# VectorE adds a matmul set's intermediate bank states straight from PSUM instead of from ScalarE's copies

## What was changed

ScalarE's three copies a set and their waits are gone. VectorE reads the three states from PSUM itself (`add_early`), and its adds now give `snap_ready`, on which TensorE waits. In a period the order of VectorE's work is rewritten: the first add stands ahead of the weight sums for the next set, the other two stand ahead of and behind the first low part of the next set, and in period 4 one operand's low part (5) stands ahead of the second add and another (6) ahead of the third.

```diff
@@ -1200,19 +1199,11 @@
                     copy(ring(wh_flat, part), set_source(slot, part))\
                         .then_inc(hi_ready if part == 3 else set_hi, 1)
 
-                def down_snapshot(q, i):
-
-                    g = ALL_SETS * k + SETS + q
-                    act.wait_ge(prod_done, 6 * g + (1, 3, 4)[i])
-                    act.wait_ge(out_ready, 3 * g - (2, 0, 1)[i])
-                    copy(snap[:, i, :], ps[:, 4 * (q % 2) + (0, 0, 2)[i], 0:HALF]).then_inc(snap_ready, 1)
-
                 def down_period(q):
 
                     g, ahead = ALL_SETS * k + SETS + q, q + 1 < DSETS
                     if q == 4:
                         hid_operand_hi(2, 5)
-                    down_snapshot(q, 0)
                     if q == 4:
                         hid_operand_hi(2, 6)
                     if q == 0:
@@ -1225,11 +1216,11 @@
                         hid_operand_hi(2, 4)
                     if q == 3:
                         hid_operand_hi(2, 1)
-                    down_snapshot(q, 1)
                     if q == 3:
                         act.wait_ge(xt_ready, 12 * k + 12)
+                        act.wait_ge(prod_done, 6 * g + 3)
                         hid_operand_hi(2, 2)
-                    down_snapshot(q, 2)
+                    act.wait_ge(prod_done, 6 * g + 4)
                     if ahead:
                         down_set_hi(q + 1, 1)
                     elif k == 0:
@@ -1745,20 +1736,21 @@
                     else:
                         dve.wait_ge(set_added, DSETS * k + q - 3)
 
-                def add_snap(q, i):
-
-                    dve.wait_ge(snap_ready, 3 * (ALL_SETS * k + SETS + q) + (1, 3, 2)[i])
+                def add_early(q, i):
+
+                    g, n = ALL_SETS * k + SETS + q, (0, 2, 1)[i]
+                    dve.wait_ge(prod_done, 6 * g + (1, 3, 4)[n])
                     wait_x_added(q)
-                    dve.scalar_tensor_tensor(out=x_part_of(q, i), in0=snap[:, (0, 2, 1)[i], :], scalar=0.25,
-                                             in1=x_part_of(q, i), op0=ALU.mult, op1=ALU.add)\
-                        .then_inc(snap_added, 1)
+                    dve.scalar_tensor_tensor(out=x_part_of(q, i), in0=ps[:, 4 * (q % 2) + (0, 0, 2)[n], 0:HALF],
+                                             scalar=0.25, in1=x_part_of(q, i), op0=ALU.mult, op1=ALU.add)\
+                        .then_inc(snap_ready, 1)
 
                 def add_bank(q, i):
 
                     g = ALL_SETS * k + SETS + q
                     if i < 3:
                         dve.wait_ge(prod_done, 6 * g + (2, 5, 6)[i])
-                        dve.wait_ge(snap_added, 3 * (DSETS * k + q) + (1, 3, 2)[i])
+                        dve.wait_ge(snap_ready, 3 * g + (1, 3, 2)[i])
                     else:
                         dve.wait_ge(unit_done, first + GU + REST + q + 1)
                         wait_x_added(q)
@@ -1769,17 +1761,21 @@
                 def down_period(q):
 
                     ahead = q + 1 < DSETS
+                    add_early(q, 0)
                     if ahead:
                         down_sums(q + 1)
-                    add_snap(q, 0)
                     add_bank(q, 0)
                     if q == 4:
                         hid_operand_lo(2, 5)
-                        hid_operand_lo(2, 6)
                     if q == 0:
                         hid_operand_lo(2, 0)
-                    if ahead and q != 4:
+                    add_early(q, 2)
+                    if ahead:
                         down_set_lo(q + 1, 0)
+                    if q == 4:
+                        hid_operand_lo(2, 6)
+                    add_early(q, 1)
+                    if ahead:
                         down_last_sum(q + 1)
                     if q == 1:
                         dve.wait_ge(xt_ready, 12 * k + 10)
@@ -1787,12 +1783,7 @@
                         token_sum(H_SOURCE[2][2], hid_quadrant(2, 1, 1), H_SOURCE[2][3])
                     if q == 3:
                         hid_operand_lo(2, 1)
-                    add_snap(q, 2)
-                    add_snap(q, 1)
                     add_bank(q, 1)
-                    if q == 4:
-                        down_set_lo(q + 1, 0)
-                        down_last_sum(q + 1)
                     if q == 0:
                         hid_operand_lo(2, 4)
                     if q == 3:
```

More of the change, by code:

```diff
@@ L226, in trunk @@
         rest_added = sem("rest_added")
-        snap_added = sem("snap_added")
         set_added = sem("set_added")
```

## The program it belongs to

```python
def swiglu(x, w_gate, w_up, w_down):
    return (jax.nn.silu(x @ w_gate) * (x @ w_up)) @ w_down
...
    x = x + 0.5 * swiglu(rmsnorm(x, ffn1_norm), ffn1_w_gate, ffn1_w_up, ffn1_w_down)
    h = rmsnorm(x, mix_norm)
    z = h @ w_in
    ...                                   # short convolution and sparse attention
    x = x + jnp.concatenate([conv_out, attn], axis=-1) @ w_out
    x = x + 0.5 * swiglu(rmsnorm(x, ffn2_norm), ffn2_w_gate, ffn2_w_up, ffn2_w_down)
```

## Where the time went without the edit

| what | value |
|---|---|
| time, median of 3 runs | 1173.44 us |
| the profiled execution: own time, span | 1175.17 us, 1173.4 us |
| busy over the span: TensorE, VectorE, ScalarE | 1161.1 us (99%), 921.2 us (79%), 522.2 us (45%) |
| the 8 down sets of k = 0, 337.0 to 435.6 us: TensorE, VectorE, ScalarE | 98.13, 91.63, 54.01 us of 98.60 |
| the 8 down sets of k = 1, 1072.3 to 1170.7 us: TensorE, VectorE, ScalarE | 97.79, 84.33, 44.05 us of 98.40 |
| VectorE adds from `snap` (L1752) | 48, 485 ns each |
| VectorE adds from a bank (L1765) | 64, 489 ns each |
| ScalarE copies to `snap` (L1049, all parts) | 156, 437 ns each |
| granted TensorE clock, in the down sets and as the mean | 1.00, 0.998 |

### Its profile

One profiled execution on the slowest core, in us unless ns is written; L12 is line 12 of the kernel. 1 busy time (PEld: TensorE's weight loads), 2 busy tenths in 40 slices (PEclk: granted clock), 3 DMA queues, 4 the chain that ended last, 5 costly groups with the idle time before them and its releaser, 6 DMA issues.

```text
span 1173.4 us, 20460 instructions
## 1 busy us (share of the span) xinstructions
PE 1161.1 (99%) x7800; PEld 1117.8 (95%) x7800; DVE 921.2 (79%) x1408; ACT 522.2 (45%) x791; POOL 62.6 (5%) x73
## 2 busy tenths in 40 slices
PE   8999999999999999999999999999999999999999
PEld 8999999999999999867999789999999999999998
DVE  5799777786989983358898864788977778798995
ACT  5254444444544553351223552534444544454452
POOL 0000000000000000003383000000000000000000
PEclk9999999999999999999999999999999999999999
DMA  7213222221243224211321023321222322224321
GB/s 259 73 37 108 72 75 103 71 92 68 99 154 108 73 89 137 72 37 37 144 73 37 1 66 96 136 74 37 101 80 71 107 71 83 78 99 153 106 95 69
DMA packets 21920, 103.98 MB, mean 89 GB/s; under 512 B 3296, under 2 KB 4960, under 8 KB 12384
## 3 DMA queue, kind: packets, MB, share of 16 engines
q1 hardware_dynamic: 20976, 99.28, 24.3%
q10 hardware_dynamic: 880, 3.82, 1.1%
HBM read 96.99 MB, written 6.10 MB: 88 GB/s over the span
## 4 chain that ended last, share of the span: by engine, by line
PE 86%; DVE 9%; issue 2%; ACT 2%; DMA 1%; ACTq 0%; DVEq 0%
PE ps L606 16%; PE ps L607 16%; PE ps L608 16%; PE ps L553 8%; PE ps L557 8%; PE ps L555 8%; PE ps L544 2%; PE ps L546 2%; PE ps L545 2%; PE ps L804 2%; PE ps L927 1%; PE ps L887 1%; PE ps L813 1%; DVE wl L1601 1%; ACT wh L1049 1%
## 5 line engine op out<-in xcount | busy, mean ns | idle before, releaser
L1049 ACT ACTIVATE wh<-raw 128x1024 fp32r<-128x1024 f32 (+3 forms) x204 | 202.2, 992 | 263.8 <-PE ps L608 146.2
L606 PE MATMUL ps<-xs,wh 128*128 128x320 f32 x976 | 301.7, 309 | 1.9 <-DVE wl L1601 1.9
L607 PE MATMUL ps<-xs,wh 128*128 128x320 f32 x976 | 301.5, 309 | 0.0
L608 PE MATMUL ps<-xs,wl 128*128 128x320 f32 x976 | 301.4, 309 | 0.0
L606 PEld LDWEIGHTS ps<-xs,wh 128*128 128x128 f32 x976 | 183.3, 188 | 2.4 <-DVE wl L1601 2.3
L608 PEld LDWEIGHTS ps<-xs,wl 128*128 128x128 f32 x976 | 183.3, 188 | 0.0
L607 PEld LDWEIGHTS ps<-xs,wh 128*128 128x128 f32 x976 | 183.3, 188 | 0.0
L553 PE MATMUL ps<-xh,wh 128*128 128x320 f32 x568 | 135.9, 320 | 0.8 <-DVE hid L2015 0.8
L557 PE MATMUL ps<-xh,wl 128*128 128x320 f32 x568 | 130.0, 310 | 0.0
L555 PE MATMUL ps<-xl,wh 128*128 128x320 f32 x568 | 129.8, 310 | 0.0
L1601 DVE TENSOR_TENSOR wl<-raw,wh 128x1024 fp32r<-128x1024 f32 (+1 forms) x108 | 112.6, 1042 | 18.9 <-ACT wh L1049 17.7
(11 more groups left out here) (265 smaller groups left out, 2103.3 us busy)
## 6 DMA issues: line engine op xcount, KB each, us to landing
raw<-gu SPq DMA_DIRECT2D x43, 1024.0 KB, 4.8
raw<-dn SPq DMA_DIRECT2D x16, 1024.0 KB, 5.0
raw<-dn SPq DMA_DIRECT2D x12, 512.0 KB, 3.7
raw<-wconv SPq DMA_DIRECT2D x6, 1024.0 KB, 4.9
raw<-wout SPq DMA_DIRECT2D x4, 1024.0 KB, 4.8
raw<-wtok SPq DMA_DIRECT2D x4, 840.0 KB, 4.4
x<-xt SPq DMA_DIRECT2D x8, 320.0 KB, 5.6
x_keep<-x SPq DMA_DIRECT2D x8, 320.0 KB, 2.2
```

The costliest lines, as they stand in the source:

```text
L606: pe.matmul(out, ah, bh, start=first, stop=False, skip_group_check=True)
L607: pe.matmul(out, ah, bl, start=False, stop=False, skip_group_check=True)
L608: return pe.matmul(out, al, bh, start=False, stop=last, skip_group_check=True)
L1049: return nc.scalar.activation(out, in_, ACT.Copy, scale=scale)
```

## Measured

Slower: a run takes 0.63% more time than it did.

The kernel became slower: 1181.51 us (median of 4, 1179.94 to 1181.63) against 1173.43 us (median of 4), a ratio of 1.0063 with a 95% interval of 1.0048 to 1.0078. In some executions of either kernel TensorE's granted clock falls to its lower level for a short stretch near the start (0.91 as the mean of 20 to 40 us), which costs about 1.7 us: three of the four runs of after and both profiled runs have it, the timed runs of before do not. The medians are therefore 1.7 us further apart than the change makes them. Like with like, the spans of the two profiled runs are 1179.8 and 1173.4 us, 6.4 us apart, and the one run of after without that stretch, 1179.94 us, is 6.5 us over the median of before.

The account below looks back on a forecast made before the run. TensorE sets the end, with VectorE's queue before its banks: 2.3 us a pass in set 4, 4.6 for both, plus 0.2 and 0.9 in sets 6 and 7, sum 5.7; forecast 1179.0 us, range 1176.3 to 1181.2.

Parts of the forecast that it names:

- the sum: Down sets, both passes: 4.6 us for set 4 plus late first adds of sets 6 and 7, 5.7 us slower.
- All that the change can win is 0.9 us: Down sets: TensorE's only two waits on VectorE's adds, one in set 4 of each pass, total 0.9 us.
- The first add ends at about 391.0, the second near 395.1, the third at 398.0: Set 4, first pass: VectorE's adds end late for products that could start at 390.0, 394.6 and 396.9 us.
- The three waits forecast for set 4: TensorE waits 1.0, 0.5 and 1.2 us for VectorE's three adds; net about 2.3 us a pass.
- the 0.5 lost before: Set 4: the 0.5 us a pass that the kernel before already lost, subtracted from the three new waits.
- the late first adds of sets 6 and 7 in the first pass: Extra splits and squares in periods 5 and 6 make these adds late by 0.2 and 0.9 us.
- The strongest other side: VectorE catches up in period 3, all adds meet their products, old 0.9 us goes: 1172.5 us; no separate chance given.

## Afterwards

### Why the prediction was right

The prediction said slower, 1179.0 us in a range of 1176.3 to 1181.2. The two profiled runs, each with a short stretch at TensorE's lower clock near the start, differ by 6.4 us, where the sum had 5.7; the ratio of 1.0063 makes 1180.8 us of the time before. The median of 1181.51 us stands a little above the range because three of its four runs had that stretch and the timed runs of before had not.

**The main cause** is VectorE's queue. VectorE, which in the kernel before was busy for 91.9 of the 99.7 us of the first pass's down sets, became the engine that frees TensorE's banks, with the freeing adds behind work that was not urgent: in period 4 behind two operand splits and a weight split, and at the start of periods 4, 6 and 7 behind the overrun of the period before. In set 4 of each pass TensorE then stood idle for 1.12, 0.25 and 0.94 us ahead of products 2, 4 and 5, and each time the add it waited for had ended 0.1 us earlier. That is 2.3 us net a pass, and 1.7 us more in sets 6 and 7 of the first pass, 6.4 us in all. It was shown by changing nothing but the order of VectorE's instructions. With the adds of period 4 ahead of its operand splits and that weight split back behind its bank add the excess fell from 6.4 to 3.2 us; with the first adds of sets 4, 6 and 7 moved into the period before as well the span came to 1.0 us over before, and with that of set 5 too the kernel took 1174.73 us against 1174.94, a ratio of 1.0002 (0.9993 to 1.0011), with every state still added by VectorE from PSUM and not one of the 48 copies back. So neither the release by VectorE nor its reads of PSUM cost time that can be seen here.

**"All that the change can win is 0.9 us"** was right in kind and a little low. ScalarE's copies gated TensorE in every set and delayed it in none: TensorE had two waits on VectorE in the down sets, one a pass, and nothing else to win back. Their 0.9 us is the listed idle time; with the restart (below) they cost 0.7 us each, 1.4 us. With all the moves the down sets won 0.2 us a pass; the profiled span was 0.8 us shorter, which is not clear in the timed runs.

**"The first add ends at about 391.0, the second near 395.1, the third at 398.0"**: they ended at 391.11, 395.11 and 398.05. An in-order queue can be added up, from start to start of the rows. That the ends agree to 0.1 us is in part luck: strictly from start to start the forecast's own steps (390.43; then 0.40 for an add, 1.81, 0.40 and 1.40; then 0.40, 1.13 and 1.40; an add ends 0.49 after its start) give 390.92, 394.93 and 397.86, and rounding upward made up for the 0.19 us by which the reordered period 3 came later. The three waits forecast for set 4, 1.0, 0.5 and 1.2 us, less the 0.5 lost before, also make 2.2 us, and not the 2.3 that went into the sum; 2.31 was measured. The Trainium skill's page "Perfetto Trace Analysis", section "Tensor Engine Instruction (MATMUL, LD_WEIGHTS)", says that VectorE's and ScalarE's queues are strictly first in, first out; this trace agrees, with VectorE's instructions in program order and no idle time from 389.49 to 397.96 us.

**The terms that were off** are the late first adds of sets 6 and 7 in the first pass: 0.2 and 0.9 us in the forecast, 0.48 and 1.23 us measured. The count ended where the add ends, and left out what TensorE needs to start again, the restart. Matmuls start 0.147 us apart here (389.63, 389.78); over the first wait it went 389.78, 391.20, 391.43, so it lost 1.36 us (1.42 and 0.23, less twice 0.147), and the listed idle time is 1.12. About 0.25 us has to be added to a wait listed in the down sets: 0.15 because a row lasts 0.30 us and the next matmul would have started halfway through it, and 0.08 because the second matmul behind a wait starts 0.23 us after the first. In set 4 that was nearly hidden. Three late adds in a row make one lag, which the restart lengthens once, behind the last; and the wait that the kernel before had there also cost 0.7 us and not the 0.5 that was taken off, since its starts are 0.78 and 0.25 us apart (TensorE before, set 4, product 6):

```profile
396.79 0.31 PE L608 MATMUL ps<-ht,wl 128*128 128x320 f32 x1
397.57 0.41 PE L606 MATMUL ps<-ht,wh 128*128 128x320 f32 x1 [0.47 <-DVE x L1765]
397.82 0.31 PE L607 MATMUL ps<-xl,wh 128*128 128x320 f32 x1
```

**The sum of 1.0, 0.5 and 1.2 us in set 4 reads as three prices, and is one lag.** When only the first adds of sets 4, 6 and 7 were moved ahead (1178.31 us without the early stretch, 4.8 us over before), the first wait vanished and the second grew from 0.25 to 1.39 us, so that set 4 lost just as much. What counts is where the last of the three adds stands in the queue, not which of them was late first.

**The strongest other side**, that VectorE catches up in period 3, did not happen: the last weight split ahead of the first add started at 389.49 after and at 389.30 before. What VectorE saved in period 3, where adds no longer stand directly behind the instruction they wait for, it spent in waits of its own, the largest 0.36 us for product 2 ahead of its second add (VectorE after, set 3):

```profile
379.58 0.49 DVE L1744 SCALAR_TENSOR_TENSOR x<-ps,x 128x320 f32<-128x320 f32 x1 [0.36 <-PE ps L607]
```

**The two halves of the change** do not add up. VectorE freeing the banks in the old order took 1205.54 us; the new order with ScalarE's copies kept took 1181.07 us, of which, in its profiled run, some 1.5 us are a stretch at TensorE's lower clock in the middle of the run. The new order takes back more than 20 us of what the first half costs by itself, but it also puts a weight split and a sum ahead of the add that frees the last product of set 4, where the kernel before had an exception for that period: with ScalarE's copies kept, TensorE waited there for 2.25 us.

### What to carry to other kernels

Before the release of a bank is moved to another engine, lay that engine's queue out in program order, with the start-to-start times of the profile, and compare the end of each freeing instruction with the start of the product that needs the bank; look first at the periods with extra work and at the ones behind them, since averages over the stage (here VectorE at 92%) hide them. Put a freeing instruction as early in the queue as its input exists, even across the border of a loop's period, and judge the lag of the whole chain: to advance one of several freeing instructions only moves the wait to the next.

### What the runs showed of the hardware

In the down sets a listed wait of TensorE cost about 0.25 us more than its idle time, and a wait of 0.2 us showed in its weight loads alone: with all adds moved ahead, no matmul was listed as waiting, while two loads a pass were, 0.21 us each, and set 4 lost 0.5 us. The Trainium skill's page "TensorE: Matmul & The Clock Gate", section "Step-by-step: what each phase is for", has weight loads run ahead of the matmuls in flight; that agrees with the load that was due at 389.60 us, ahead of the end of product 1 at 389.86.

VectorE's add of 128x320 float32 took a median of 485 ns with the state in SBUF (kernel before) and 489 ns with the state in PSUM (after). The page "VectorE: DVE Perf Modes" of the Trainium skill, section "The TRN2 errata — SBUF-src ops pay a fixed extra latency per instruction", has a table with a fixed 120 cycles from PSUM and 58 from SBUF, which would be an estimated 65 ns more at the 0.96 GHz that it states; with x as the other operand in SBUF, this case shows 4. The same section says that its 58 is too small for a bf16 copy, where about 150 cycles were measured.

TensorE's granted clock fell to its lower level, 1.2 of 2.4 GHz, in some executions and not in others that had done the same before. Near the start it was 0.50 over 30 to 32 us in the profiled run of the kernel before, and 1.00 there in the profiled run with only period 4 reordered, the code up to there being the same; in both TensorE had just waited for 1.22 us and was busy for 0.9 to 1.0 of the 2 us from 26 to 28. One kernel's runs differ by it too (the kernel before at 1173.3 to 1173.8 or at 1174.9 to 1175.3 us). In the run with ScalarE's copies and the new order it also fell behind a wait of 2.25 us in the first pass (0.62 over 400 to 404 us), and not behind the equal wait of the second pass, which ended at 1137.5 (1.00 over 1136 to 1143 us); with VectorE freeing the banks in the old order it was the same, with waits of 2.27 us (0.63 over 400 to 404 us, and 1.00 over 1150 to 1156). What decides between the two is open.
